# Attention gate and last recurrent quarter as three rounded products per tile

**Trace summary.** The page is one execution under the profiler, slowest core; times in us unless marked ns, Lnnn a source line. Parts: engine busy times, 40 slices in busy tenths (PEclk is TensorE's granted clock), DMA queues, the critical chain, the costliest instruction groups (busy, mean ns, idle before and its releaser), DMA issues.

```text
span 2689.8 us, 44167 instructions
## 1 busy us (share of the span) xinstructions
PE 2679.5 (100%) x15336; PEld 2348.9 (87%) x15336; DVE 1977.5 (74%) x2594; ACT 1197.8 (45%) x1533; POOL 5.7 (0%) x12
## 2 busy tenths in 40 slices
PE   9999999999999999999999999999999999999999
PEld 7888888888888888888888888888888888888888
DVE  6747577777777788667787776699878876688865
ACT  2004354555555444444444443366544444444443
POOL 0000000000000000000000000000000000000000
PEclk9999999999999999999999999999999999999999
DMA  9986665555556666666666666644566666666664
GB/s 342 366 278 191 205 192 191 165 174 163 160 164 196 188 195 190 198 190 195 189 194 188 196 200 190 188 157 140 181 188 195 196 191 192 192 190 195 196 202 155
DMA packets 705780, 528.18 MB, mean 196 GB/s; under 512 B 32221, under 2 KB 694559, under 8 KB 705439
## 3 DMA queue, kind: packets, MB, share of 16 engines
q1 hardware_dynamic: 701872, 523.73, 63.9%
q10 hardware_dynamic: 3823, 3.31, 0.4%
HBM read 523.80 MB, written 2.10 MB: 196 GB/s over the span
## 4 chain that ended last, share of the span: by engine, by line
PE 97%; DVE 2%; ACT 1%; issue 0%; DMA 0%; DVEq 0%; SPq 0%; ACTq 0%
PE acc L707 80%; PE acc L845 3%; PE acc L1039 2%; PE acc L833 2%; PE turned L845 2%; PE sums L845 2%; PE mixed L960 1%; PE sums L1191 1%; DVE pro_ada L1915 0%; DVE wr L1841 0%; PE scores L1184 0%; PE sums L745 0%; PE mixed L961 0%; PE sums L916 0%; PE scores L946 0%
## 5 line engine op out<-in xcount | busy, mean ns | idle before, releaser
L707 PE MATMUL acc<-stream,wr 128*128 128x512 f32 (+1 forms) x7680 | 1328.4, 333 | 0.3 <-DVE wr L1841 0.3
L707 PEld LDWEIGHTS acc<-stream,wr 128*128 128x128 f32 x7680 | 1159.1, 188 | 156.0 <-issue 3.8
L1841 DVE TENSOR_TENSOR wr<-raw,wr 128x1024 fp32r<-128x1024 f32 x832 | 998.5, 1222 | 318.2 <-ACT wr L1367 308.6
L1367 ACT ACTIVATE wr<-raw 128x1024 fp32r<-128x1024 f32 x832 | 871.1, 1058 | 693.8 <-PE acc L707 678.1
L707 PE MATMUL acc<-ys,wr 128*128 128x512 f32 (+1 forms) x4264 | 732.4, 332 | 1.0 <-DVE wr L1841 0.9
L707 PEld LDWEIGHTS acc<-ys,wr 128*128 128x128 f32 x4264 | 642.7, 188 | 85.3 <-DVE wr L1841 1.5
L707 PE MATMUL acc<-wr,stream 128*128 128x512 f32 (+1 forms) x1024 | 182.7, 338 | 0.0
L707 PEld LDWEIGHTS acc<-wr,stream 128*128 128x128 f32 x1024 | 157.0, 188 | 22.5 <-issue 0.5
L1725 ACT ACTIVATE ffn_cv<-ffn_cv 128x256 f32<-128x256 f32 x88 | 36.9, 419 | 245.4 <-DVE ffn_cv L2459 245.4
L1851 DVE TENSOR_REDUCE ffn_ug<-acc 128x512 f32<-128x1024 f32 x88 | 107.8, 1225 | 35.3 <-PE acc L707 35.3
L1874 DVE TENSOR_TENSOR ys<-tmp,ys 128x256 f32 (+3 forms) x108 | 51.2, 474 | 76.0 <-ACT ys L1373 73.4
(11 more groups left out here) (334 smaller groups left out, 1546.1 us busy)
## 6 DMA issues: line engine op xcount, KB each, us to landing
raw<-in_ffn_w_up SPq DMA_DIRECT2D x704, 256.0 KB
raw<-in_ffn_w_down SPq DMA_DIRECT2D x160, 512.0 KB
raw<-in_a_w_qkv SPq DMA_DIRECT2D x96, 512.0 KB
raw<-in_b_w_kv SPq DMA_DIRECT2D x64, 512.0 KB
aring<-in_w_ada SPq DMA_DIRECT2D x96, 256.0 KB, 6.6
w<-in_w_in SPq DMA_DIRECT2D x48, 512.0 KB
raw<-in_w_ada SPq DMA_DIRECT2D x32, 512.0 KB, 5.1
raw<-in_w_out SPq DMA_DIRECT2D x32, 512.0 KB
```

Of the source, the lines that this page charges most:

```text
L707: mm = pe.matmul(*ops, start=first and ops is wide, stop=last and ops is wide)
L1367: f(half_of(0, s), raw[:, s, :], ACT.Copy)\
L1841: tt(half_of(1, s), raw[:, s, :], half_of(0, s), ALU.subtract).then_inc(T.unit_split[s].sem, 1)
```

**Timings so far.**

| what | before |
|---|---|
| time, median of 3 | 2692.35 us (2692.2 to 2693.52) |
| the profiled execution: its own time, its span | 2691.99 us, 2689.8 us |
| TensorE matmul busy | 2679.5 us (100%) |
| VectorE busy | 1977.5 us (74%) |
| ScalarE busy | 1197.8 us (45%) |
| DMA, mean over the span | 196 GB/s |
| chain that ended last | TensorE 97%, VectorE 2%, ScalarE 1% |

**Reference program.**

```python
mod = silu(c) @ w_ada + b_ada                      # 6144 columns
shift, scale, gate = split(mod, 3)
h = rms_norm(x) * (1 + scale) + shift              # 256 x 2048
xr, gr, qc, kvc, kr, ga = split(h @ w_in, (1024, 1024, 512, 512, 64, 1024))
y_rnn = rg_lru(xr, ...) * silu(gr)                 # recurrent branch
y_att = latent_attention(qc, kvc, kr, ...) * silu(ga)
x = x + gate * (concat(y_rnn, y_att) @ w_out)
```

**Patch.** The 4 units of the last `gr` quarter and the 16 units of `ga` are now split as the later stages split theirs: ScalarE rounds the unit to its high part into one of three places, VectorE subtracts in place to leave the low part in one of five places, and TensorE forms three fp32r products per tile. `xm` is split too: its high part takes the place of `h`, which ScalarE's queue stores to DRAM before and SyncE's queue loads back after. The 32 gate rows are loaded and accumulated earlier, into two sums with places of their own. The recurrent gate weights load later, and the first `w_out` units start at slot 0 with other waits.

```diff
-for _n in range(ONE_UNITS):
+for _n in range(GR_AT):
...
-    if _n == ONE_UNITS - 8:
-        _at = ONE_SPACE // 2
...
+LOW_PLACES, HIGH_PLACES = [5, 6, 0, 1, 2], [7, 4, 3]
+HIGH_SPAN = [None] * GR_AT
+for _n in range(ONE_UNITS - GR_AT):
+    for _spans, _place in ((ONE_SPAN, LOW_PLACES[(_n + 2) % 5]), (HIGH_SPAN, HIGH_PLACES[_n % 3])):
+        _spans.append((_place * UK * 256, (_place + 1) * UK * 256))
...
+ONE_FREE = [max(users_of(ONE_SPAN[n], n) + [n - ONE_RING + 1, 0]) for n in range(ONE_UNITS)]
+HIGH_FREE = [max(users_of(HIGH_SPAN[n], n)) if n >= GR_AT else 0 for n in range(ONE_UNITS)]
...
-FIRST_SLOT = 2
+FIRST_SLOT = 0
...
# SyncE: loads
-            sp.wait_ge(F.rgw_zeroed.sem, 1)
...
+            for _ in range(RING):
+                gate_load()
             for i in range(4):
                 quarter_load(i, 3)
+                if i >= 2:
+                    gate_load()
-            for what, g in U_PAIRS:
+            for n, (what, g) in enumerate(U_PAIRS):
...
                 gate_load()
+                if n == 6:
+                    recurrent_load()
             for i in range(4):
                 quarter_load(4 + i, 3)
-                gate_load()
+                for _ in range((2, 1, 2, 4)[i]):
+                    gate_load()
             for n in range(N_GA):
                 pair_load(GA + 256 * (n // 4), n % 4)
-                if n < GATE_LOADS - N_U - 4:
-                    gate_load()
+                if n == 0:
+                    for _ in range(3):
+                        gate_load()
...
                 pair(w_out, cols)
+                if n == 0:
+                    for u in range(4):
+                        tiles_back = slice(u * UK, (u + 1) * UK)
+                        sp.wait_ge(F.w1_used.sem, ONE_UNITS - 3 + u)
+                        sp.dma_start(h[:, tiles_back, :], h_kept[:, tiles_back, :]).then_inc(F.h_back.sem, 16)
# TensorE
+            def three_products(out, high, low, j, k, k0, first, last):
+
+                cols = slice(j * P, (j + 1) * P)
+                x_high, x_low = xm_high[:, k0 + k, :], xm_low[:, k0 + k, :]
+                pe.matmul(out, high[:, k, cols], x_high, start=first, stop=False)
+                pe.matmul(out, high[:, k, cols], x_low, start=False, stop=False)
+                return pe.matmul(out, low[:, k, cols], x_high, start=False, stop=last)
...
-                if slot == 3:
+                if slot == 0:
                     gate_sums(0)
-                if slot == 19:
+                if slot == 10:
                     gate_sums(1)
...
-                    w = unit_tiles(one_unit())
+                    high, low = split_unit()
                     for k in range(UK):
                         for j in range(2):
-                            mm = pe.matmul(bank(b + j)[:, 0:TOK], w[:, k, j * P:(j + 1) * P], xm[:, u * UK + k, :],
-                                           start=u == 0 and k == 0, stop=u == 3 and k == UK - 1)
+                            mm = three_products(bank(b + j)[:, 0:TOK], high, low, j, k, u * UK, u == 0 and k == 0,
+                                                u == 3 and k == UK - 1)
# ScalarE
-                        act.wait_ge(F.w1_used.sem, ONE_UNITS if s < FIRST_SLOT else ONE_UNITS - 4)
+                        act.wait_ge(F.w1_used.sem, ONE_UNITS - 2 if s < RING // 2 else ONE_UNITS)
...
+            act.wait_ge(F.w1_used.sem, QUARTER_AT[2])
+            act.dma_start(h_kept, h[:, :, :]).then_inc(F.h_kept.sem, 16)
+            act.wait_ge(F.h_kept.sem, 16)
+            act.wait_ge(F.xm_ready.sem, KT)
+            for u in range(4):
+                f(xm_high[:, u * UK:(u + 1) * UK, :], xm[:, u * UK:(u + 1) * UK, :], ACT.Copy).then_inc(F.high_ready.sem, 1)
...
+            def high(count=1):
...
+                    act.wait_ge(F.w1_in[n % ONE_RING].sem, UNIT * (n // ONE_RING + 1))
+                    act.wait_ge(F.w1_used.sem, HIGH_FREE[n])
+                    f(high_tiles(n), unit_tiles(n), ACT.Copy).then_inc(F.high_out.sem, 1)
...
+                if n == N_U - 1:
+                    high(2)
...
             gates(3)
+            high()
...
             w.then_inc(*T.act_step.one())
+            high()
...
             w.then_inc(T.for_dve.sem, 1)
+            high()
...
                     if it < 3:
                         act.preload_act_table_set(LN_EXP)
+                high(2 if hd < 7 else 1)
# VectorE
+            def low(count=1):
...
+                    dve.wait_ge(*F.high_out.next())
+                    tt(low_tiles(n), unit_tiles(n), high_tiles(n), ALU.subtract).then_inc(F.low_out.sem, 1)
...
+            gate_row(4)
+            for u in range(3):
+                xm_lows(u)
+            gate_row(4)
             lora_out("q")
             rnn_in(0)
+            gate_row(2)
             lora_out("kv")
+            gate_row(2)
             rope_key()
...
             rnn_in(3)
+            xm_lows(3)
             for n in range(N_U + 2):
+                if n >= N_U:
+                    low()
                 if n == 3:
                     conv(3)
                 elif n:
-                    gate_row()
-                if n >= N_U:
-                    gate_row()
+                    gate_row(2 if n >= 10 else 1)
...
-            for i in range(4):
+            for i in range(3):
+                low()
                 rnn_gate(i)
             for hd in range(8):
                 it = hd // 2
                 maxima(hd % 2, SM1, F.scores_ready)
+                if hd == 0:
+                    rnn_gate(3)
...
                 latent_weights(hd)
-                gate_row()
-                gate_row()
+                low(2 if hd < 7 else 1)
...
+            dve.wait_ge(F.h_back.sem, 4 * 16)
             residual_product(gated=True, gain=VEC["attn_norm_g_2"])
```

More of the change, by code:

```diff
@@ L90, with users_of @@
     _at += _size
-ONE_FREE = [max([m + 1 for m in range(n) if ONE_SPAN[m][0] < ONE_SPAN[n][1] and ONE_SPAN[n][0] < ONE_SPAN[m][1]]
-                + [n - ONE_RING + 1, 0]) for n in range(ONE_UNITS)]
+LOW_PLACES, HIGH_PLACES = [5, 6, 0, 1, 2], [7, 4, 3]
[3 more added lines that the diff above has]
+        _spans.append((_place * UK * 256, (_place + 1) * UK * 256))
+def users_of(span, n):
+    return [m + 1 for m in range(n) for used in (ONE_SPAN[m], HIGH_SPAN[m])
+            if used and used[0] < span[1] and span[0] < used[1]]
+ONE_FREE = [max(users_of(ONE_SPAN[n], n) + [n - ONE_RING + 1, 0]) for n in range(ONE_UNITS)]
+HIGH_FREE = [max(users_of(HIGH_SPAN[n], n)) if n >= GR_AT else 0 for n in range(ONE_UNITS)]
 XR_BANK, U_BANK, GR_BANK = [None, None, 0, 1], [(n + 2) % 4 for n in range(N_U)], [0, 1, 2, 3]
@@ L238 @@
      "one_scores_ready", "one_scores_read", "one_mixed_ready", "one_mixed_read", "one_heads_out", "rgw_zeroed", "pack_in",
-     "ada_product"]
+     "ada_product", "high_ready", "high_out", "low_out", "h_kept", "h_back"]
     + [f"ada_in{s}" for s in range(ADA_RING)] + [f"w1_in{s}" for s in range(ONE_RING)]
@@ L250, in __init__ @@
          self.scores_ready, self.scores_read, self.mixed_ready, self.mixed_read, self.heads_out, self.rgw_zeroed,
-         self.pack_in, self.ada_product, *slots) = [Tally(s) for s in sems]
+         self.pack_in, self.ada_product, self.high_ready, self.high_out, self.low_out,
+         self.h_kept, self.h_back, *slots) = [Tally(s) for s in sems]
         self.ada_in, slots = slots[:ADA_RING], slots[ADA_RING:]
@@ L328, in program @@
         h = sb("h", [KT, TOK])
+        xm_high = nc.alloc_sbuf_tensor_at("xm_high", [P, KT, TOK], F32R, offset=nc.sbuf_base - KT * TOK * 4)
+        h_kept = nc.dram_tensor("h_kept", (P, KT, TOK), F32, kind="Internal").ap()
         begin_at("weights_gap", WEIGHTS_STEP)
@@ L331, in program @@
         wr = sb("wr", [2, SLOT_PAIR], F32R)
-        w1 = nc.alloc_sbuf_tensor_at("w1", [P, ONE_SPACE], F32, offset=-(-wr_at // 32) * 32)
+        w1_at = wr_at + SLOT_PAIR * 4 - ONE_SPACE * 2
+        w1 = nc.alloc_sbuf_tensor_at("w1", [P, ONE_SPACE], F32, offset=w1_at)
+        w1_split = nc.alloc_sbuf_tensor_at("w1_split", [P, ONE_SPACE], F32R, offset=w1_at)
         raw = sb("raw", [RING, UK * 256])
@@ L369, in program @@
         xm = nc.alloc_sbuf_tensor_at("xm", [P, KT, TOK], F32, offset=xs_at)
+        xm_low = nc.alloc_sbuf_tensor_at("xm_low", [P, KT, TOK], F32R, offset=xs_at)
         half = nc.alloc_sbuf_tensor_at("half", [P, KT, TOK], F32, offset=xs_at + KT * TOK * 4)
-        gate_sum = nc.alloc_sbuf_tensor_at("gate_sum", [P, GATE_COLS], F32, offset=xs_at + KT * TOK * 4)
+        gate_sum = [None, nc.alloc_sbuf_tensor_at("gate_sum1", [P, GATE_COLS], F32, offset=xs_at + KT * TOK * 4)]
         ys = moving_tiles(nc.alloc_sbuf_tensor_at("ys", [P, GROUP * 2 * TOK + 2 * MOVING_SHIFT // 4], F32R, offset=base), GROUP)
@@ L395, in program @@
         rgw = o("rgw", [2, 8, P])
+        gate_sum[0] = nc.alloc_sbuf_tensor_at("gate_sum0", [P, GATE_COLS], F32, offset=o.at)
         p1 = [o(f"p{e}", [3 * P]) for e in range(2)]
```

(76 more changed lines are left out.)

**Predicted.** TensorE was taken to bound the stretch of the 20 units, busy for all 97.3 us. From 2692.35 us, 16 us saved and 7.5 us given back made 2684 us; predicted 2683.5 us, range 2677 to 2691 us.

**After the run.** About level: a run takes 0.17% more time than it did.

| what | before | after |
|---|---|---|
| time, median of 20 runs each | 2692.65 us | 2697.39 us |
| ratio, 95% interval | | 1.0017 (1.0011 to 1.0024) |
| the profiled execution: its own time, its span | 2691.99 us, 2689.8 us | 2696.26 us, 2694.5 us |
| TensorE / VectorE / ScalarE busy, us | 2679.5 / 1977.5 / 1197.8 | 2673.6 / 2005.2 / 1220.7 |

What follows compares the result with a forecast made beforehand.

Steps and rivals of the forecast that it cites:

- the sum: Whole kernel: 2692.35 us less 16 us for 160 products plus 7.5 us of waits, giving 2684 us.
- early gate rows: Stages before the 20 units: with the residual's store they delay these stages; no separate size or chance given.
- way to the other side: VectorE's and ScalarE's two-head loop sets the pace, earlier stages are delayed, gate keeps 97 us: 2697 us; no own chance.
- the likeliest case: Whole kernel: faster by over 0.2%, chance 0.72, with 2683.5 us predicted.
- The gain per product: Gate's 160 products on TensorE: 0.448 us falls to about 0.346 us each, removing 16 us.
- The first splits: Start of the 20 units: they stand behind gate rows that land late, costing about 3 us.
- Few waits in the later heads: Odd heads: ScalarE's split comes about 7.5 us late, TensorE has some 8 us of work; waits about a microsecond.
- Their loop: VectorE's and ScalarE's loop over two heads, not TensorE, sets the pace; part of the 2697 us case, no own chance.
- The join with `w_out`: Start of `w_out`: last head, last split and first new splits queue up, costing about 3 us.
- worst case: Gate keeps its 97 us, stages before are delayed and the joins add a few: 2697 us; no own chance.
- 7.5 us were given back: Waits in later heads, at the first splits and at `w_out`, together 7.5 us off the gain.
- The store of the residual to DRAM: Stages before the 20 units: with early gate rows it delays them, in the 2697 us case; no own size.

**Why the prediction was wrong.**

The main cause of the measured outcome: one load in a queue. VectorE was given the 12th gate row just ahead of the attention key's scaling, and that row's load stood in SyncE's queue behind projection weights which wait for TensorE to free their place. VectorE waited 4.2 us for it, the key came at 210.7 instead of 203.7 us, TensorE stood 4.4 us and then ran about 5 us at half clock: some 7 us. Moving only three gate loads, this one and the two before it, further ahead in that queue gave back 6.6 us (2697.4 to 2690.75 us), and keeping the moved gate rows while undoing the three products left the kernel at 2699.9 us, 7.5 us over the kernel before.

- **Where it failed: the sum had no term for the stages ahead of the 20 units.** The prediction named early gate rows as a way to the other side, but priced them at zero in the likeliest case. What can be read before the run is the order: the gate load stands behind loads that wait for products of TensorE, and the old timeline has the key's scaling end only 1.8 us before TensorE takes it (204.2 us, TensorE at 206.0 us). A gate row that delays the key by more than that stops TensorE.
- **The gain per product was mis-sized.** The forecast was 0.448 us less 0.346 us, 16 us for 160 tiles. Start to start a float32 tile took 0.432 us and the three rounded products 0.361 us, so the gain is 11.4 us. Two errors: busy time divided by count holds each group's tail, which overlaps what follows (a run of 48 records is listed with 10.52 us, but the next matmul starts 10.36 us after the first); and three separate matmuls of 256 columns cost more than one of 512 and one of 256 (before, 237 such records fill the 40 us from 400 us, so about 0.34 us a pair). The Trainium skill, "Perfetto Trace Analysis", section "Tensor Engine Instruction (MATMUL, LD_WEIGHTS)", says that a matmul's end in the profile is an estimate; these rows agree, and starts are the safer measure.
- **The first splits were rightly expected to be late:** 3 us were forecast behind gate rows that land late, 3.8 us were measured. The slow clock behind that wait, 15 matmuls at 0.213 instead of 0.118 us or 1.4 us, was left out. Taking the first splits ahead of the rows gave back 4.2 us.
- **Few waits in the later heads was right:** a microsecond or so was forecast, and after the first one TensorE waited 1.0 us for splits in the other 19 units. Throughput sufficed: VectorE was busy for 68.4 and ScalarE for 57.2 of the 92.6 us up to `w_out`. Their loop was not the pace: with the gate loads and the first three splits both earlier the gain was kept, at 2687.3 us.
- **The join with `w_out` was over-sized:** 3 us were forecast for the last head, the last split and the first new splits; 0.6 us of waits were measured at `w_out`, and 0.55 us for the last split, part of the 1.0 us above.
- The prediction's own worst case named 2697 us, and that was the time, but by another sum: the 20 units did not keep their 97.1 us (they took 88.7 us), and the stages ahead and the first split put them 12.4 us later. It named the early gate rows rightly; that its time came out is luck.

With both orders mended, the gate loads and the first splits, the kernel takes 2687.3 us, ratio 0.9979 (0.997 to 0.9988) to the kernel before, and the forecast of 2683.5 us is 3.8 us too low. The mis-sized product accounts for 4.6 us; against that, the waits for splits, sums and `w_out` in that trace, with about 1.5 us for a stretch of half clock, come to some 6 us where 7.5 us were given back. The rest is not assigned. The change was sound and its order was not.

The store of the residual to DRAM, the other half of the prediction's way to the other side, costs nothing that the timelines show. TensorE was 0.66 us late at 192 us (192.42 for 191.76 us), but it was as late at 140 us (140.13 for 139.47 us), before the store was issued at 144.2 us, and 0.65 us late already in the first 13 us. What stays open is why TensorE runs at half clock in the middle of the 20 units in some executions, with no wait before it.

**What to carry to other kernels.**

Work moved into an engine's idle time costs nothing only if its data is there: follow its load back through the queue that issues it, and ask what that queue waits for just before. Put work that may come late behind what the busy engine needs next. Take a matmul's cost from start to start within an unbroken run, and add to a wait of the matmul engine of some 4 us the slow clock that followed it here.

**What the runs showed of the hardware.**

A wait of 4.4 us cost TensorE about 7 us: from 211 to 216 us the granted clock was 0.50, the 1.2 GHz level, and a stretch of products that takes 7.07 us took 8.94 us. After the wait of 3.8 us the products ran at 0.213 us instead of 0.118 us for about 3 us. With the first splits earlier the wait was 1.2 us, and the clock stayed at 1.00 behind it. The Trainium skill, "TensorE: Matmul & The Clock Gate", section "Part 1: The HAM clock gate", tells of the same two levels and that idleness is followed by the lower one; the trace agrees, with 0.50 and 1.00. The lower level also came without a wait: with the gate loads and the first splits both earlier, products ran at 0.213 us for 3.3 us behind 16 products of one column that had taken 1.7 us, with TensorE busy throughout.
